# Hymba layer with grouped experts: row numbers read from the slot table, the first tile turned in halves, and unread products ahead of it

### What is the reference?

```python
def hier_moe(h, wg, bg, we, be, w_gate, w_up, w_down):   # 1024 tokens, D = 1024
    xt = h.reshape(T, D)
    g_logits = (xt @ wg) + bg                            # 4 groups, top 1
    ...
    top_logit, top_e = lax.top_k(e_logits, 2)            # top 2 of 8 experts in the group
    gates = p_grp * jax.nn.softmax(top_logit, axis=-1)
    flat_id = (grp * 8 + top_e).reshape(-1)              # 32 experts
    order = jnp.argsort(flat_id)
    tok = order // 2
    xs = xt[tok]
    hg = lax.ragged_dot(xs, w_gate, sizes)               # 1024 -> 512
    hu = lax.ragged_dot(xs, w_up, sizes)
    ys = lax.ragged_dot(jax.nn.silu(hg) * hu, w_down, sizes)   # 512 -> 1024
    ys = ys * gates.reshape(-1)[order][:, None]
    return zeros.at[tok].add(ys)
```

### Which lines change?

It touches the first expert tile only. The gathers of tiles 0 and 1 read their row numbers directly from the slot table, with no copy to `idx1`. The rows of tile 0 are turned in two halves of four blocks, each half with a bank, a copy and a subtraction of its own; the products of the first weight chunk wait for the first half alone. VectorE takes the fourth gate-and-up chunk behind the rows instead of ahead of them. Between the table and the gather's landing TensorE is given 20 bf16 products of 512 columns into a bank that the first gate product then starts anew, so nothing reads them.

```diff
--- before.py
+++ after.py
@@ -320,6 +320,7 @@
         y_done, idx_first, idx1_set, idx2_set, moe_done = (
             sem(n) for n in ("y_done", "idx_first", "idx1_set", "idx2_set", "moe_done"))
         y_out, y_more = [sem("y_out0"), sem("y_out1")], sem("y_more")
+        first_turned, first_hi_done, first_lo_done = sem("first_turned"), sem("first_hi_done"), sem("first_lo_done")
         yin_sem = [sem(f"yin{t}") for t in range(T)]
         h1_done, h2_done, out_done = sem("h1_done"), sem("h2_done"), sem("out_done")
 
@@ -675,7 +676,10 @@
                 send_rows(n - 2, b, y_out[b])
 
             for b in range(2):
-                fetch_rows(b, b, rows_in[b], idx_first, b + 1)
+                pool.indirect_dma_start(
+                    out=xg[b][:, :], out_offset=None, in_=hn2_dram,
+                    in_offset=bass.IndirectOffsetOnAxis(ap=slots[:, b, 0:1], axis=0),
+                    bounds_check=last_token, oob_is_err=False).then_inc(rows_in[b], 16)
             for n in range(2):
                 turned_then_fetch(n, n, rows_in[n])
             for n in range(2, 4):
@@ -895,6 +899,12 @@
                 act.wait_ge(rows_turned, i + 1)
                 copy(xT_hi[:, :, :], PS[1][:, :].rearrange("p (k n) -> p k n", n=P)).then_inc(xT_hi_done, 1)
 
+            def turn_first_rows():
+                act.wait_ge(first_turned, 1)
+                copy(xT_hi[:, 0:4, :], bank(2).rearrange("p (k n) -> p k n", n=P)).then_inc(first_hi_done, 1)
+                act.wait_ge(rows_turned, 1)
+                copy(xT_hi[:, 4:KD, :], bank(3).rearrange("p (k n) -> p k n", n=P)).then_inc(xT_hi_done, 1)
+
             def gate_out(i):
                 act.wait_ge(gu_used, GU * i + 2)
                 nc.scalar.activation(gact[:, :], bank(0), ACT.Silu).then_inc(silu_done, 1)
@@ -919,7 +929,7 @@
             nc.scalar.activation(gexp[:, :, :], gd[:, :, :], ACT.Exp).then_inc(gexp_done, 1)
             act.wait_ge(dm_ready, 1)
             nc.scalar.activation(r8["e2"][:, :], r8["dm"][:, :], ACT.Exp).then_inc(e2_done, 1)
-            turn_rows(0)
+            turn_first_rows()
             split_down(0, (1,))
             gate_out(0)
             turn_rows(1)
@@ -1329,9 +1339,9 @@
             link(dve.reciprocal(R8["gate1"], R8["den"]))
             link(dve.tensor_tensor(R8["gate2"], R8["gate1"], R8["e2"], ALU.mult))
 
-            def split_gate_up(i):
-
-                for c in range(GU):
+            def split_gate_up(i, chunks=range(GU)):
+
+                for c in chunks:
                     dve.wait_ge(gu_hi_done, GU * i + c + 1)
                     dve.tensor_tensor(ew_lo[:, c, :], ew_raw[:, c, :], ew_hi[:, c, :].bitcast(F32), ALU.subtract)\
                         .then_inc(gu_lo_done, 1)
@@ -1348,6 +1358,14 @@
                 dve.tensor_tensor(xT_lo[:, :, :], PS[1][:, :].rearrange("p (k n) -> p k n", n=P),
                                   xT_hi[:, :, :].bitcast(F32), ALU.subtract).then_inc(xT_lo_done, 1)
 
+            def turn_first_rows():
+                dve.wait_ge(first_hi_done, 1)
+                dve.tensor_tensor(xT_lo[:, 0:4, :], bank(2).rearrange("p (k n) -> p k n", n=P),
+                                  xT_hi[:, 0:4, :].bitcast(F32), ALU.subtract).then_inc(first_lo_done, 1)
+                dve.wait_ge(xT_hi_done, 1)
+                dve.tensor_tensor(xT_lo[:, 4:KD, :], bank(3).rearrange("p (k n) -> p k n", n=P),
+                                  xT_hi[:, 4:KD, :].bitcast(F32), ALU.subtract).then_inc(xT_lo_done, 1)
+
             def product_out(i):
                 dve.wait_ge(gu_used, GU * i + GU)
                 dve.wait_ge(silu_done, i + 1)
@@ -1363,8 +1381,9 @@
                 with dve.If(expert_of(dve, o) < NE):
                     split_gate_up(o + NE)
 
-            split_gate_up(0)
-            turn_rows(0)
+            split_gate_up(0, range(GU - 1))
+            turn_first_rows()
+            split_gate_up(0, (GU - 1,))
             split_down(0, (0,))
             split_down(0, (1,))
             product_out(0)
@@ -1663,6 +1682,8 @@
                                 stop=(ct == 2 * T - 1))
             ins.then_inc(table_ready, 1)
 
+            unread = hot_row[:, 0:4, :].rearrange("p c n -> p (c n)")
+
             def turn_rows(b, landed, times):
 
                 pe.wait_ge(landed, 16 * times)
@@ -1674,6 +1695,8 @@
                     c, row = 2 * which + kk // (KD // 2), kk % (KD // 2)
                     if row == 0:
                         pe.wait_ge(gu_lo_done, GU * i + c + 1)
+                        if isinstance(i, int) and i == 0 and c == 1:
+                            pe.wait_ge(xT_lo_done, 1)
                     ins = product(bank(which), xT_hi[:, kk, :], xT_lo[:, kk, :], by_row(ew_hi, c)[:, row, :],
                                   by_row(ew_lo, c)[:, row, :], kk == 0, kk == KD - 1)
                     if row == KD // 2 - 1:
@@ -1717,8 +1740,14 @@
 
             pe.wait_ge(lg_done, T)
             pe.wait_ge(slots_ready, 1)
-            turn_rows(0, rows_in[0], 1)
-            gate_and_up(0)
+            for n in range(20):
+                pe.matmul(bank(0)[:, :], identb[:, :], unread[:, :], start=True, stop=True)
+            pe.wait_ge(rows_in[0], 16)
+            turn(bank(2), xg[0][:, :], 4).then_inc(first_turned, 1)
+            turn(bank(3), xg[0][:, BANK:], 4).then_inc(rows_turned, 1)
+            pe.wait_ge(first_lo_done, 1)
+            side(0, 0)
+            side(0, 1)
             turn_rows(1, rows_in[1], 1)
             overlapped(1)
             turn_rows(0, rows_in[0], 2)
```

### Where does the old version spend its time?

How to read it: one execution, slowest core, us unless ns; L and a number is a source line. 1 busy time by engine, 2 the same in 40 slices (tenths; PEclk the granted TensorE clock), 3 DMA queues, 4 the chain that set the end, 5 groups by cost and what they waited for, 6 DMA issues and landing times.

```text
span 1220.9 us, 15188 instructions
## 1 busy us (share of the span) xinstructions
PE 1095.4 (90%) x5344; PEld 897.4 (73%) x5345; DVE 825.3 (68%) x797; ACT 666.8 (55%) x803; POOL 361.1 (30%) x450
## 2 busy tenths in 40 slices
PE   5999999969997899962899999999999999999930
PEld 4888888846885678862688888888888888888820
DVE  5422136665676443359489899888898898988826
ACT  5222122133675443232378778777787877878720
POOL 4038039930275433102021312222122112222110
PEclk9999999995998999985899999999999999999975
DMA  8211110030010010151699999999999999999729
GB/s 282 85 45 51 52 43 9 1 138 17 19 35 19 19 36 35 70 225 38 256 356 381 386 387 381 391 409 385 400 403 373 390 382 386 370 367 364 281 95 395
DMA packets 66572, 267.37 MB, mean 219 GB/s; under 512 B 15073, under 2 KB 15713, under 8 KB 49633
## 3 DMA queue, kind: packets, MB, share of 16 engines
q1 hardware_dynamic: 55584, 245.82, 52.6%
q0 software_dynamic: 9792, 16.80, 3.7%
q10 hardware_dynamic: 1152, 4.19, 0.8%
HBM read 259.96 MB, written 25.69 MB: 234 GB/s over the span
## 4 chain that ended last, share of the span: by engine, by line
PE 82%; DVE 7%; POOL 4%; ACT 2%; DMA 2%; issue 2%; POOLq 0%; SPq 0%; ACTq 0%; DVEq 0%
PE ps L1543 12%; PE ps L1545 12%; PE ps L1544 12%; PE ps L1696 10%; PE ps L1417 7%; PE ps L1701 5%; PE ps L1427 5%; PE ps L1429 5%; PE ps L1428 5%; PE ps L1508 4%; PE ps L1538 2%; POOL rp L575 1%; POOL inv L537 1%; DVE h L1408 1%; PE ps L1632 1%
## 5 line engine op out<-in xcount | busy, mean ns | idle before, releaser
L720 ACT ACTIVATE ew_hi<-ew_raw 128x2048 fp32r<-128x2048 f32 x198 | 374.2, 1914 | 74.6 <-DMA ew_raw<-in_expert_w_up 45.3
L1336 DVE TENSOR_TENSOR ew_lo<-ew_raw,ew_hi 128x2048 fp32r<-128x2048 f32 x132 | 296.2, 2288 | 31.0 <-ACT ew_hi L720 30.3
L1543 PE MATMUL ps<-ew_hi,xT_hi 128*128 128x512 f32 x528 | 210.6, 399 | 7.1 <-DVE ew_lo L1336 4.8
L1545 PE MATMUL ps<-ew_hi,xT_lo 128*128 128x512 f32 x528 | 207.2, 393 | 0.0
L1544 PE MATMUL ps<-ew_lo,xT_hi 128*128 128x512 f32 x528 | 206.8, 392 | 0.0
L1343 DVE TENSOR_TENSOR ew_lo<-ew_raw,ew_hi 128x2048 fp32r<-128x2048 f32 x66 | 150.0, 2291 | 23.6 <-ACT ew_hi L720 23.5
L659 POOL COPY idx<-slots 128x1 int32 (+1 forms) x33 | 42.0, 1273 | 291.7 <-ACT y L720 291.7
L1427 PE MATMUL ps<-w_hi,hn_lo 128*128 128x512 f32 x320 | 125.6, 393 | 0.8 <-DVE w_lo L1021 0.8
L1428 PE MATMUL ps<-w_lo,hn_hi 128*128 128x512 f32 x320 | 124.9, 390 | 0.0
L1429 PE MATMUL ps<-w_hi,hn_hi 128*128 128x512 f32 x320 | 124.8, 390 | 0.0
L1543 PEld LDWEIGHTS ps<-ew_hi,xT_hi 128*128 128x128 f32 x528 | 100.1, 190 | 27.6 <-issue 5.0
(11 more groups left out here) (255 smaller groups left out, 1867.4 us busy)
## 6 DMA issues: line engine op xcount, KB each, us to landing
ew_raw<-in_expert_w_gate SPq DMA_DIRECT2D x66, 1024.0 KB, 7.8
ew_raw<-in_expert_w_up SPq DMA_DIRECT2D x66, 1024.0 KB, 8.6
ew_raw<-in_expert_w_down SPq DMA_DIRECT2D x66, 1024.0 KB, 7.2
w_raw<-in_w_in SPq DMA_DIRECT2D x40, 256.0 KB, 2.7
yin<-expert_rows SPq DMA_DIRECT2D x8, 1024.0 KB, 12.2
xin<-in_x SPq DMA_DIRECT2D x8, 512.0 KB, 8.4
wo_raw<-in_w_out SPq DMA_DIRECT2D x1, 4096.0 KB, 12.9
h<-in_x SPq DMA_DIRECT2D x8, 512.0 KB, 3.4
```

Source lines behind the costliest of these rows:

```text
L720: return nc.scalar.activation(dst, src, ACT.Copy)
L1336: dve.tensor_tensor(ew_lo[:, c, :], ew_raw[:, c, :], ew_hi[:, c, :].bitcast(F32), ALU.subtract)\
L1543: pe.matmul(dst, hi, w_hi, start=first, stop=False)
L1545: return pe.matmul(dst, lo, w_hi, start=False, stop=last)
```

### How long did it take before?

| | before |
|---|---|
| median of three runs | 1223.02 us |
| the profiled execution: time | 1222.74 us |
| its span | 1220.9 us |
| TensorE (PE) busy | 1095.4 us, 90% |
| weight loads (PEld) busy | 897.4 us, 73% |
| VectorE (DVE) busy | 825.3 us, 68% |
| ScalarE (ACT) busy | 666.8 us, 55% |
| GpSimd (POOL) busy | 361.1 us, 30% |
| granted TensorE clock, mean | 0.947 |

### What was predicted before the run?

Behind the first expert tile TensorE, hardly idle, was taken as the bound. Products starting 3.2 us sooner, through the earlier landing and the halves, plus 1.4 us from the clock made 4.6 us: 1218.4 us, range 1215.8 to 1221.4.

### Faster or slower?

New time over old: 0.9968, so close to no change.

| | before | changed |
|---|---|---|
| median of 20 runs each | 1223.51 us (1221.31 to 1230.9) | 1221.87 us (1216.59 to 1224.6) |
| mean of the same runs | 1225.2 us | 1221.6 us |
| ratio to before, 95% interval | | 0.9968 [0.9955, 0.9981] |
| the profiled execution: time, span | 1222.74, 1220.9 us | 1218.45, 1216.6 us |
| granted TensorE clock, mean | 0.947 | 0.950 |

The kernel became faster by 0.32%, 3.9 us of 1223, with an interval from 2.3 to 5.5 us. The medians lie only 1.6 us apart and the means 3.6, since both samples spread over 8 to 10 us and not evenly. Applied to the 1223.02 us of before the ratio gives 1219.1 us.

The account below looks back on a forecast made before the run.

Parts of the forecast that it names:

- the sum: Whole kernel: products of the first expert tile start 3.2 us sooner, and with the clock 4.6 us, or 0.4%.
- Removing the copy of the row numbers lets the rows land 0.6 us sooner: First tile's gather: 1.12 us between copy start and issue, 0.6 counted as saved, rows landing near 570.7 us.
- a chance for more: First gather, 2.98 us issue beside VectorE's subtractions: slipping ahead of them, with the clock rising early, would pass 0.5%; chance 0.24.
- The unread products end about when the rows land, after 6.7 us: TensorE before the first tile: about 11 slow and 9 fast products make 6.7 us, to about 570.4, meeting the landing.
- Halves, at the high clock, cut the way from landed rows to first product from 4.4 to 1.9 us: First tile's rows: transposes about 0.45 us, half copy 0.6, half subtraction 0.7, with handovers 1.9 instead of 4.4.
- The high clock gives 1.4 us on the first products: First expert products on TensorE: seven at 0.43 us run at 0.22 instead, 1.4 us.
- the clock outlasts the short waits: TensorE at the first tile: the high clock was assumed to last through the short waits; no size of its own.
- 3.2 forecast for the start of the products: First expert tile: the products start near 572.6 us instead of 575.8, 3.2 us sooner.
- the gain reaches the end: Behind the first tile TensorE has hardly an idle moment, so what is won there should reach the kernel's end.
- Within 0.5%, at 1218.4 us, between 1215.8 and 1221.4: Whole kernel: 1218.4 us, range 1215.8 to 1221.4; within 0.5% was given a chance of 0.73.

### Why the sum was too large, though the direction was right

The main cause of the measured gain is the shorter way from the landed rows to the first product of the first expert tile: 2.1 us instead of 4.4, with the landing itself unmoved at 7.7 us after the routing table is ready. With 20 runs each the changed kernel took 0.9968 of the time before, [0.9955, 0.9981], and it starts its first product 2.3 us sooner after the table. Of that, turning the rows in two halves carries most: with the unread products (the 20 given to TensorE while the gather is under way) left out the first product still started 1.85 us sooner, with the rows turned whole again only 0.94. In time neither kernel was clear of the one before, 0.9984 [0.9962, 1.0007] and 0.9999 [0.9986, 1.0012], so that these shares come from the traces, one of each. By the end of the first tile's gate and up products the two parts are nearer to each other: 1.2 us for the halves alone, 0.8 for the unread products alone, 2.1 together.

**Removing the copy of the row numbers lets the rows land 0.6 us sooner: wrong.** They landed 7.73 us after the table before and 7.72 after; with the copy put back into the changed kernel it was 7.70. The gather was issued 0.36 us sooner, but its issue on GpSimd took 3.34 us instead of 2.98. In both kernels VectorE's first weight subtraction begins 0.96 us after the table, and the issue ends 3.5 us after that. With VectorE kept idle until the rows were there the issue took 1.32 us and the rows were there within 5.7 us. So the subtractions set the landing. From the same rows, as a reading of lengths that nothing tests further: a subtraction takes 2.2 us, so in both kernels the issue began under the first one and ended 1.2 us behind its end, about what the whole issue takes with VectorE idle. The prediction, which had seen the 2.98 us beside the subtractions and named the contention as a chance for more, counted the issue as if it moved freely. The Trainium skill, "SBUF — State Buffer", section "SBUF: two separate sides", says that VectorE and GpSimd share a port pair, and that a VectorE operation with two SBUF inputs holds it for the whole instruction, if it starts first, against a GpSimd operation that reads SBUF. The subtraction started first in both kernels (562.77 us against 562.90 for the issue in the changed one), it has two SBUF inputs, and the gather reads its row numbers from SBUF, so the 3.34 against 1.32 us agree with that, while no run here shows the port itself.

**The unread products end about when the rows land, after 6.7 us: near, but the wait in between mattered.** They ended 6.1 us after the table, and as the rows came at 7.7, TensorE stood idle for 1.66 us before the transposes.

**Halves, at the high clock, cut the way from landed rows to first product from 4.4 to 1.9 us: right.** It was 2.1: 0.67 us until ScalarE could copy, 0.61 copy, 0.70 subtraction, and the handovers. The second half and the fourth weight subtraction, begun at 572.10 us and 2.28 long, hid under the first products.

**The high clock gives 1.4 us on the first products: wrong in the profiled execution.** It was assumed, without a row for it, that the clock outlasts the short waits. The granted clock was 1.00 over the transposes and 0.53 over the next nine products (3.66 us), after 1.66 us of idle ahead of the transposes and 0.98 behind them. The low stretch of the first tile was even two products longer than before (nine in 3.66 us against seven in 3.00), and this step gave a loss of 0.3 us instead of a gain of 1.4. With eight more unread products, which close the first of the two idle stretches, the products ran at 0.23 us and ended 1.7 us sooner than in the changed kernel; from the start of the first to the end of the last they took 11.2 us against 12.5 in the kernel before, a gain of 1.3, close to the term of the prediction. With 28 and four more behind the transposes the clock held as well. So the mechanism exists, and the 20 products ended too early for the landing that there was. But with 20 of them and the copy of the row numbers put back the clock held too, over 1.19 us of idle and 0.97, so that with 20 it seems to depend on the execution.

**The sum: 4.6 us forecast.** From the traces it is 2.1 us at the end of the first tile's products (3.2 forecast for the start of the products and 2.3 measured, then 1.4 forecast for the clock and -0.3 measured) and 2.5 at the end of the span. That the gain reaches the end was right. How much of it does is less sure than the figures at the first tile: beside the changed kernel, the one with 28 unread products was 1.7 us ahead at the first tile and 1.0 at the end of the span, the one with 28 and the four more 1.2 and 2.3. The measured ratio says 3.9 us, with 2.3 to 5.5 as its interval, so its lower end fits the traces. Part of the rest may be executions in which the clock did hold, as it did with the copy put back, where nothing in the edit favoured it and the products ended 1.6 us sooner; counted from the table, that kernel reached its end 5.1 us sooner than the one before. How often that happens in the changed kernel no trace here tells, and it stays open.

**Within 0.5%, at 1218.4 us, between 1215.8 and 1221.4: right by the ratio, less so by the median.** The ratio gives 1219.1 us on the 1223.02 of before, and the 4.6 us forecast lies inside its interval. With the earlier landing and the clock both missing in the profiled execution, that the figure came so near is in part luck. By its median it is less near: the median of the changed kernel's own 20 runs is 1221.87, just past the range, beside 1223.51 for the kernel before in the same runs. Such a figure moves with the sample: the table was ready anywhere between 561.8 and 569.8 us in the eight traces, in code that no edit touched.

### What carries over to other kernels?

Count two traces from a common event ahead of the change, and read off which event the next one keeps its distance to. Here the end of the gather's issue kept its 3.5 us and the landing its 6.8 from the start of VectorE's first long subtraction, not from the start of the issue, so taking a step out of GpSimd's path gave nothing, while reordering VectorE behind the gather brought the rows 2 us forward and the first product 1.05. Where an engine is kept busy to hold its clock, let the filler reach up to the real work: 20 products that ended 1.66 us early were followed by real ones at 1.2 GHz, 28 that reached the landing by real ones at 2.4, in both kernels that had them. But a filler that outlasts the wait delays the work: with the rows there at 5.7 us, the 20 held TensorE until 6.9.

### What did the runs show of the hardware?

Whether TensorE keeps its clock over two short idle stretches can differ between executions of nearly the same code, with 1.1 us of transposes at 2.4 GHz between the stretches each time: with 1.66 and 0.98 us of idle the products that followed began at 1.2 GHz (granted clock 0.53), with 1.19 and 0.97 at 2.4 (granted clock 1.00). One execution of each was traced.

The first indirect gather of 128 rows took GpSimd 1.32 us to issue with VectorE idle, and 2.98 to 3.34 us beside VectorE's fp32 subtractions of 128x2048.

Much of the spread in when the table is ready goes with the granted clock in the attention stage. The stretch from 360 to 400 us of the changed kernel, then of the one with the rows turned whole, with the busy times of PE, PEld, DVE, ACT and POOL, then PEclk, DMA share and GB/s:

```profile
360.00:400.00 40.00, 31.08 (x205) 23.74 (x205) 25.31 (x41) 23.48 (x71) 24.92 (x18) 0.96 0.09 27
```

```profile
360.00:400.00 40.00, 31.73 (x177) 23.96 (x176) 25.07 (x39) 22.53 (x60) 23.43 (x15) 0.79 0.09 27
```

At a granted clock of 0.96 the table was ready at 561.80 us, at 0.79 at 569.84. In the kernel before it was 0.91 and 563.63 us. What sets the clock there is open. Those 8 us are more than all that the change could give, so that a gain of this size is seen sooner in the trace than in the time.
